# A hybrid attention layer on one core: the split of the last product's weights and the order of joins and drains

### What does this kernel compute?

```python
hn = _rmsnorm(h, pre_norm_gain[layer])
proj = jnp.einsum('bsd,de->bse', hn, w_in[layer])        # 2048 -> 6144
q, k, v, g_a, u_b, g_b = jnp.split(proj, split_at, axis=-1)
y_a = _stick_breaking(heads(q), heads(k), heads(v))      # 8 heads of 128
y_a = y_a.transpose(0, 2, 1, 3).reshape(b, s, D_SB) * jax.nn.silu(g_a)
y_b = _multiscale_pool(u_b, w_pool[layer], pool_scale[layer]) * jax.nn.silu(g_b)
mix = jnp.concatenate([y_a, y_b], axis=-1)
out = jnp.einsum('bse,ed->bsd', mix, w_out[layer])       # 2048 -> 2048
h = h + _rmsnorm(out, post_norm_gain[layer])
```

### Which lines change?

The high parts of kind 5's four weight blocks get a place of their own, the operand of kind 1, which is spent by then. Their splits are issued among those of the four steps ahead, in the order of `SPLIT_ORDER`, and the four steps are run for token tile 0 entire and then for token tile 1. The gains of the first four joined tiles, two means and `join_c12` follow the loop. The residual of token tiles 0 and 1 is loaded in one transfer each to the place of kind 2's operand. Elsewhere, orders are altered: `x_hi`, `x_lo`, `w_hi` and `w_lo` of values step 5 against the spread of the norm's factor, the sums `a_sum4(3)` and `w_sum(0, 6)`, the drains of the values in unit 0, and some of the splits around the end of the last unit.

```diff
+LAST = LATE_OF[5, 0]
+SPLIT_ORDER = list(range(LAST - PAIRS)) + [t for q in range(PAIRS) for t in (LAST - PAIRS + q, LAST + q)]
+SPLIT_AT = {t: n for n, t in enumerate(SPLIT_ORDER)}
...
+        def late_hi(t):
+            if t < LAST:
+                return hi_slot(t)
+            a = OP_AT[1] * OPERAND + (t - LAST) * QUARTER
+            return a_ops[:, a:a + QUARTER]
...  sync
+                if t == LATE_STEPS - 1:
+                    sp.wait_ge(late_done, LATE_OF[2, PAIRS - 1] + 1)
+                    for s in TAIL_ROWS:
+                        sp.dma_start(tail_rows(s, 0, D), x[s]).then_inc(tail_loaded[s], 16)
...  scalar
             square_of(3)
+            x_hi_of(5)
+            w_hi_of(5)
             for i in range(2, V_STEPS):
...
-                    if u == 0 and p < 3:
-                        for s in ((2, 3), (0, 1), (2, 3))[p]:
-                            v_drain(int(p > 0), s)
+                    if u == 0 and p in (1, 3, 4):
+                        for s in {1: (2, 3), 3: (0, 1), 4: (2, 3)}[p]:
+                            v_drain(int(p > 1), s)
...
-            gate_sigmoid(h, 0)
             mix_hi_of(10)
             mix_hi_of(11)
+            gate_sigmoid(h, 0)
...
-            for t in range(LATE_STEPS - 2):
+            for t in range(LAST - 2):
                 late_hi_of(t + 2)
+                if t + 2 >= LAST - PAIRS:
+                    late_hi_of(t + 2 + PAIRS)
...  vector
+            x_lo_of(5)
             dve.wait_ge(rstd_ready, 1)
...
+            w_lo_of(5)
-            for i in range(2, V_STEPS):
+            for i in range(3, V_STEPS):
...
                     w_sum(0, 2)
+                    a_sum4(3)
...
+            o_lo_of(1)
             combine(LAST_UNIT, 6)
             gate_logsig_of(h, 0)
-            o_lo_of(1)
...
-                if t == LATE_OF[4, PAIRS - 1] + 2:
-                    for n in range(4):
-                        rows_gain(*FORM_TILES[n])
-                if t == LATE_OF[4, PAIRS - 1] + 3:
-                    row_mean(2)
-                    row_mean(3)
-                if t == LATE_OF[3, PAIRS - 1] + 1:
-                    join_c12(0)
-                    join_c12(1)
+                if t + 2 >= LAST - PAIRS:
+                    late_lo_of(t + 2 + PAIRS)
+            for n in range(4):
+                rows_gain(*FORM_TILES[n])
+            row_mean(2)
+            row_mean(3)
+            join_c12(0)
+            join_c12(1)
...  tensor
-            for t in range(FORM, LATE_STEPS - 2):
+            for t in range(FORM, LAST):
                 form_step(t)
-            t = LATE_STEPS - 2
-            pe.wait_ge(late_split, t + 1)
-            form_tile(t, 0)
-            pe.wait_ge(late_split, t + 2)
-            form_tile(t + 1, 0).then_inc(c11_done, 1)
-            form_tile(t, 1)
-            form_tile(t + 1, 1).then_inc(c11_done, 1)
+            pe.wait_ge(kept, 2)
+            for i in range(2):
+                for t in range(LAST, LATE_STEPS):
+                    if i == 0:
+                        pe.wait_ge(late_split, SPLIT_AT[t] + 1)
+                    mm = form_tile(t, i)
+                mm.then_inc(c11_done, 1)
```

More of the change, by code:

```diff
@@ L125, in slot_turns @@
         lands(("half", j), half_slot(j))
-    for t in range(LATE_STEPS + 2 * TT):
+    for t in range(LATE_STEPS + 4):
         lands(("late", t), late_slot(t))
@@ L348, in hybrid_layer @@
         c11_done = sem("c11_done")
+        tail_loaded = [sem(f"tail_loaded{s}") for s in TAIL_ROWS]
         POOL_CONSTS = 4
@@ L396, in out_weights_of, with tail_rows @@
             return w_out[KK * dc + q // 2][:, a:a + QUARTER]
+        def tail_rows(s, a, b):
+            return x_rows[:, s * D + a:s * D + b]
         def late_base(t):
@@ L577, in _ @@
             load_late(RAW_SLOTS + 2)
-            for t in range(LATE_SLOTS, LATE_STEPS + 2 * TT):
+            for t in range(LATE_SLOTS, LATE_STEPS + 4):
                 sp.wait_ge(late_done, t - LATE_SLOTS + 1)
                 load_late(t)
+                if t == LATE_STEPS - 1:
+                    sp.wait_ge(late_done, LATE_OF[2, PAIRS - 1] + 1)
+                    for s in TAIL_ROWS:
+                        sp.dma_start(tail_rows(s, 0, D), x[s]).then_inc(tail_loaded[s], 16)
             stored = 0
@@ L685, in _ @@
                             act.activation(rstd_part(to, q), turned_part(q), ACT.Copy).then_inc(rstd_spread, 1)
-                if i + 3 < V_STEPS:
+                if 2 < i < V_STEPS - 3:
                     x_hi_of(i + 3)
-                if i > 2:
+                if i > 3:
                     w_hi_of(i + 2)
@@ L700, in _ @@
                             v_drain(0, 1)
+                            w_hi_of(V_STEPS + 2)
                         for op in (S4, S3, A12, A22):
@@ L825, in _ @@
                         copy_out(u - 1, 6)
-                    if step_of(u, p) + 2 < STEPS:
+                    if 0 < step_of(u, p) - V_STEPS < STEPS - V_STEPS - 2:
                         w_hi_of(step_of(u, p) + 2)
-                    if u == 0 and p < 3:
-                        for s in ((2, 3), (0, 1), (2, 3))[p]:
-                            v_drain(int(p > 0), s)
+                    if u == 0 and p in (1, 3, 4):
+                        for s in {1: (2, 3), 3: (0, 1), 4: (2, 3)}[p]:
+                            v_drain(int(p > 1), s)
                     if r == 0:
@@ L949, in late_hi_of @@
                         act.wait_ge(s_split, 3 * PAIRS)
-                else:
-                    act.wait_ge(late_done, t - HI_SLOTS + 1)
-                act.activation(hi_slot(t), late_raw(t), ACT.Copy).then_inc(late_hi_done, 1)
+                elif t < LAST:
+                    act.wait_ge(late_done, t - HI_SLOTS + 1)
+                else:
+                    act.wait_ge(late_done, LATE_OF[1, PAIRS - 1] + 1)
+                act.activation(late_hi(t), late_raw(t), ACT.Copy).then_inc(late_hi_done, 1)
             def rows_square(s, dc):
@@ L1157, in _ @@
                     if part == 2:
-                        a_sum4(q)
+                        if i < V_STEPS - 1:
+                            a_sum4(q)
+                        else:
+                            w_sum(0, 6)
                         a_lo_of(q, S4)
@@ L1311, in _ @@
                         combine(u - 1, 6)
-                    if p == 0:
+                    if p == 0 and u > 0:
                         w_sum(u, 6)
@@ L1315, in _ @@
                         w_sum(u + 1, 2)
-                    if u == 0 and p < 3:
-                        a_lo_of(3, (S3, A12, A22)[p])
+                    if u == 0 and p in (1, 2):
+                        a_lo_of(3, (S3, A12)[p - 1])
+                    if u == 0 and p == 2:
+                        a_lo_of(3, A22)
                     if u == 0 and p == 1:
@@ L1385, in _ @@
                     if last:
-                        if p in (2, 3):
-                            mix_lo_of(2 * p - 4)
-                            mix_lo_of(2 * p - 3)
+                        if p == 2:
+                            for k in range(4):
+                                mix_lo_of(k)
                         if p == 5:
@@ L1448, in late_lo_of @@
             def late_lo_of(t):
-                dve.wait_ge(late_hi_done, t + 1)
-                dve.tensor_tensor(late_raw(t, True), late_raw(t), hi_slot(t).bitcast(F32),
+                dve.wait_ge(late_hi_done, SPLIT_AT[t] + 1)
+                dve.tensor_tensor(late_raw(t, True), late_raw(t), late_hi(t).bitcast(F32),
                                   ALU.subtract).then_inc(late_split, 1)
@@ L1573, in row_final @@
                 for a, b in final_pieces(s):
-                    t = LATE_STEPS + 2 * n + a // QUARTER
-                    dve.wait_ge(raw_loaded[late_slot(t)], TURN["late", t])
+                    if s in TAIL_ROWS:
+                        dve.wait_ge(tail_loaded[s], 16)
+                        residual = tail_rows(s, a, b)
+                    else:
+                        t = LATE_STEPS + 2 * n + a // QUARTER
+                        dve.wait_ge(raw_loaded[late_slot(t)], TURN["late", t])
+                        residual = late_raw(t)[:, a % QUARTER:a % QUARTER + b - a]
                     rows = rows_part(s, a, b)
-                    dve.scalar_tensor_tensor(rows, rows, out_rstd[:, s:s + 1],
-                                             late_raw(t)[:, a % QUARTER:a % QUARTER + b - a],
+                    dve.scalar_tensor_tensor(rows, rows, out_rstd[:, s:s + 1], residual,
                                              ALU.mult, ALU.add).then_inc(final_done, 1)
@@ L1854, in late_weights @@
                 cols = slice(k * BANK, (k + 1) * BANK)
-                return hi_slot(t)[:, cols], late_raw(t, True)[:, cols]
+                return late_hi(t)[:, cols], late_raw(t, True)[:, cols]
             def plain_step(t):
@@ L1907, in form_step @@
                         pe.wait_ge(joined, 2)
-                    if p == 5:
-                        pe.wait_ge(kept, 2)
```

### What did one profiled run look like?

One profiled execution on the slowest core, in us unless ns is written; L12 is line 12 of the kernel. 1 busy time (PEld: TensorE's weight loads), 2 busy tenths in 40 slices (PEclk: granted clock), 3 DMA queues, 4 the chain that ended last, 5 costly groups with the idle time before them and its releaser, 6 DMA issues.

```text
span 740.0 us, 9850 instructions
## 1 busy us (share of the span) xinstructions
PE 714.3 (97%) x3744; PEld 609.5 (82%) x3744; DVE 581.2 (79%) x729; ACT 432.1 (58%) x570; POOL 70.9 (10%) x93
## 2 busy tenths in 40 slices
PE   6999999999999999999999999999999999999993
PEld 5778878888888898888898888888887888888872
DVE  3499978888798888987897977898887974466667
ACT  4754466656766657666756666665677433243551
POOL 0000000110020110011110011020000000001000
PEclk9999999999999999999999999999999999999997
DMA  8954525666747756657566666656744326467956
GB/s 295 389 154 111 161 73 159 167 172 180 175 114 171 194 149 174 172 153 171 168 143 174 177 151 163 179 122 188 181 151 143 113 70 191 138 192 210 316 192 256
DMA packets 39120, 128.59 MB, mean 174 GB/s; under 512 B 4385, under 2 KB 5409, under 8 KB 38433
## 3 DMA queue, kind: packets, MB, share of 16 engines
q1 hardware_dynamic: 32016, 102.78, 42.0%
q0 software_dynamic: 6912, 25.17, 19.5%
q10 hardware_dynamic: 144, 0.01, 0.0%
HBM read 123.74 MB, written 4.19 MB: 173 GB/s over the span
## 4 chain that ended last, share of the span: by engine, by line
PE 77%; DVE 11%; ACT 5%; issue 3%; DMA 2%; SPq 1%; POOL 1%; DVEq 0%; POOLq 0%; ACTq 0%
PE ps L1733 33%; PE ps L1735 17%; PE ps L1672 8%; PE ps L1673 8%; PE ps L1671 8%; DMA x_rows<-x 2%; DVE raw_lo L1038 2%; DVE mix L1075 1%; PE ps L1763 1%; PE ps L1761 1%; ACT w_hi L618 1%; DVE a_ops L1107 1%; DVE a_ops L1105 1%; DVE mix L1577 1%; DVE a_ops L1290 1%
## 5 line engine op out<-in xcount | busy, mean ns | idle before, releaser
L1733 PE MATMUL ps<-a_ops,w_hi 128*128 128x512 f32 x1120 | 394.4, 396 | 2.5 <-ACT p_neg L716 1.6
L1735 PE MATMUL ps<-a_ops,raw_lo 128*128 128x256 f32 x1120 | 314.0, 280 | 0.0
L1733 PEld LDWEIGHTS ps<-a_ops,w_hi 128*128 128x128 f32 x1120 | 210.0, 187 | 51.3 <-issue 2.4
L1038 DVE TENSOR_TENSOR raw_lo<-raw,w_hi 128x1024 fp32r<-128x1024 f32 x155 | 188.0, 1219 | 33.8 <-ACT w_hi L618 32.5
L1735 PEld LDWEIGHTS ps<-a_ops,raw_lo 128*128 128x128 f32 x1120 | 211.7, 189 | 0.4
L618 ACT ACTIVATE w_hi<-raw 128x1024 fp32r<-128x1024 f32 x155 | 163.4, 1055 | 65.1 <-PE ps L1735 61.4
L1671 PE MATMUL ps<-w_hi,a_ops 128*128 128x512 f32 x176 | 68.8, 391 | 0.8 <-DVE raw_lo L1451 0.8
L1673 PE MATMUL ps<-w_hi,a_ops 128*128 128x512 f32 x176 | 68.7, 390 | 0.0
L1626 POOL DMA_DIRECT2D raw<-w_heads x40 | 34.9, 872 | 306.3 <-DMA raw<-w_heads 298.8
L1451 DVE TENSOR_TENSOR raw_lo<-raw,w_hi 128x1024 fp32r<-128x1024 f32 x27 | 33.1, 1224 | 32.3 <-ACT w_hi L952 32.3
L1672 PE MATMUL ps<-raw_lo,a_ops 128*128 128x512 f32 x136 | 53.0, 389 | 0.0
(11 more groups left out here) (197 smaller groups left out, 996.2 us busy)
## 6 DMA issues: line engine op xcount, KB each, us to landing
raw<-w_heads SPq DMA_DIRECT2D x100, 512.0 KB, 4.7
raw<-w_heads POOLq DMA_DIRECT2D x40, 512.0 KB, 6.9
raw<-w_out SPq DMA_DIRECT2D x35, 512.0 KB, 4.8
raw<-w_v SPq DMA_DIRECT2D x15, 512.0 KB, 10.1
mix<-xT SPq DMA_DIRECT2D x16, 256.0 KB, 10.0
x_rows<-x SPq DMA_DIRECT2D x4, 1024.0 KB, 14.3
raw_more<-w_out SPq DMA_DIRECT2D x6, 512.0 KB, 5.9
out<-mix SPq DMA_DIRECT2D x6, 512.0 KB, 2.7
```

Of the source, the lines that this page charges most:

```text
L1038: dve.tensor_tensor(raw_slot(raw_lo, slot), raw_slot(raw, slot), hi_slot(g).bitcast(F32), ALU.subtract).then_inc(w_split, 1)
L1733: pe.matmul(dst, hi[:, w], a_ops[:, a:a + SEQ], start=k == 0 and p in (0, 1, 5), stop=False, skip_group_check=True)
L1735: mm = pe.matmul(dst[:, HALF:SEQ], lo[:, w], a_ops[:, a:a + HALF], start=False, stop=k == KH - 1, skip_group_check=True)
```

### How fast was the old version?

| | |
|---|---|
| median of 3 runs | 740.51 us |
| profiled execution, its span | 741.75 us, 740.0 us |
| TensorE matmul busy | 714.3 us, 97% |
| VectorE busy | 581.2 us, 79% |
| ScalarE busy | 432.1 us, 58% |
| granted TensorE clock, mean | 0.993 of full speed |
| matmuls' share of the chain that ended last | 77% |

### Faster or slower?

Run time went down by 1.6%.

The changed kernel takes 728.85 us (728.54 to 729.36) against 740.83 us of the kernel before beside it: a ratio of 0.984, 95% interval 0.9822 to 0.9857, some 12.0 us less. The two profiled executions lie 13.1 us apart (spans 740.0 and 726.9 us), since the one of before was 0.9 us above its median; sizes from the two traces are to be read with that in mind.

The account below looks back on a forecast made before the run. TensorE was taken to bound the kernel up to the last products, VectorE at the end. 740.5 - 4.0 (upstream waits) - 4.9 (end) = 731.6 us, 8 times in 10 between 729.6 and 734.2.

Parts of the forecast that it names:

- three waits of TensorE upstream: Values 2.4 us, unit 0 1.6 us, head of the output product 0.7 us: 4.7 us, of which 4.0 were counted.
- splits that leave VectorE's stream at the end: Four kind 5 splits of 1.22 us each leave VectorE's stream between 714.08 and 722.74, ending it about 4.9 us sooner.
- 0.7 us off: Upstream waits: 4.0 counted of 4.7 us, since VectorE is nearly full during the values and part may return later.
- a place to put the splits: VectorE's idle time ahead of the first row finished at the end, 2.40 us just before the first split, takes the splits.
- The case for slower: Two splits between steps make TensorE wait some 1.8 us in each of four; about 743.4 us; chance of slower 0.03.

### Why was the prediction right in its direction and wrong in its size?

The kernel went from 740.83 to 728.85 us because TensorE lost nearly all its waits on the other engines, about 7.3 us ahead of the last product (kind 5), and because VectorE's work behind the joins became 5.9 us shorter. That is 13.2 us for two traces 13.1 us apart; the medians are 12.0 us apart. With the changes to the last product's splits, tiles, joins and loads alone (the end's part) the kernel took 735.84 us, 5.7 us less than before; so 6.3 of the 12.0 us come from the orders further ahead. Put back one at a time, the three groups of these orders cost 4.8 us together by the ratios and 7.2 us by the medians. The forecast was 731.6 us with 729.6 as its lower bound: 4.0 us from three waits of TensorE upstream, and 4.9 us from splits that leave VectorE's stream at the end. Direction and both places were right, both terms too small.

**Upstream, 4.0 us forecast, about 7.3 us in the trace.** Three steps of that term failed.

- It took 0.7 us off "since VectorE is nearly full during the values and a part may come back as a later wait". Nothing came back. With the old order of values step 5 put back alone (its parts split behind the spread of the norm's factor) the kernel took 731.11 us; TensorE fell 2.66 us behind at step 5 and was still 2.48 us behind at its last matmul.
- It named three waits, 4.7 us, and left out the small ones. TensorE waited 0.2 us more in unit 0 and 0.5 us in the last unit, places that the diff touches too. With the orders around the last unit put back alone the kernel took 731.28 us: 1.22 us of loss in the last unit, where the forecast had nothing, and 1.02 us at the head of the output product, where it had 0.7.
- It read the price of a wait as its row's number. Put back, the wait at values step 5, 2.43 us, set TensorE back by 2.66, and two waits in unit 0, 0.41 and 1.64 us, by 2.46 together: some 0.2 us more for each.

The 0.50 us between units 4 and 18 have no edit of the change in their units. Most is one wait of 0.4 us on q_lo that stood at 195 us before; with the end's part alone it had gone from there, and TensorE lost as much again at 537 us, and with the orders around the last unit put back such a wait, of 0.2 us, stood at 419 us. What sets the place of that wait stays open.

**The end, 4.9 us forecast, 5.9 us in the trace.** That VectorE bounds the end was right: the turn of the two token tiles, which makes TensorE deliver tile 0 earlier, was worth only 0.8 us in the trace (without it 729.49 us), while VectorE's low parts moved back behind the joins made the last addition 3.40 us later (732.38 us). What failed is the sum of "four splits of 1.22 us". Of the four, one still stands behind the joins, as the loop of the changed kernel writes its last `late_lo_of` behind `join_second`; so three left, 3.66 us. The rest is the 2.40 us that VectorE sat idle ahead of the first split, waiting for ScalarE's high part, which stood behind the squares of four tiles. The forecast took this idle time for a place to put the splits; it was itself on the path, and went, since the high parts now stand ahead of the squares. 3.66 + 2.40 = 6.06 us, against 5.88 us measured from the first join to the last addition; rows of VectorE overlap a little, and with 1.14 us from one start to the next the sum is 5.82 us. The 3.40 us are shown by a run, the rest by subtraction.

**The case for slower**, two splits for each step making TensorE wait, did not come: TensorE waits for no split of kind 5 at all. VectorE's idle times of 1.5 us in three of these four steps became 0.4 us, and the added splits fitted between. That case's own sum was also off: 734.6 and 8.3 us make 742.9 us, not 743.4.

The Trainium skill advises, in "Perfetto Trace Analysis", section "Optimization Strategy", to take the gaps of the most contended engine within each regime and to ask which wait blocks it. The trace agrees: behind its start TensorE's gaps were 6.9 us in all and went to 0.2 us, and where VectorE was the last to finish, the gap of 2.40 us on VectorE was the one to count.

### What carries over to other kernels?

Where one engine is busy for 97% of the span, add up all its waits in the places that a change touches, the short ones too, and take them in full unless a row shows what will refill them. Where another engine runs out the end, count on its stream the work that leaves it and the idle time in front of that work: the idle time belongs to the path if its releaser is moved as well. An engine that has several jobs in program order holds up the one that is needed first; drains and squares can stand behind a copy that the busiest engine waits for. Here ScalarE's drains, which waited 1.95 us for VectorE, stood in front of such a copy, and TensorE waited 1.64 us.

### What did the runs show of the hardware that was not expected?

A wait of TensorE costs more than the idle time of its row: 2.58 for 2.35 us in the values before, 1.02 for 0.74 us at the head of the output product. For the former the trace before has:

```profile
35.90 0.39 PE L1673 MATMUL ps<-w_hi,x_lo 128*128 128x512 f32 x1
38.64 0.48 PE L1671 MATMUL ps<-w_hi,x_hi 128*128 128x512 f32 x1 [2.35 <-DVE raw_lo L1038]
38.96 0.39 PE L1672 MATMUL ps<-raw_lo,x_hi 128*128 128x512 f32 x1
```

Without a wait these matmuls start 0.23 us apart, but their records last 0.39 us. The idle time is counted from the end of the record in front, so it leaves out 0.16 us of the delay; and the matmul behind the first starts 0.32 us after it instead of 0.23.

The first matmuls start 0.43 us apart and later ones 0.23 us, and the place of the switch differs between executions (10.2 us in the trace before, 12.3 us with the end's part alone), though the granted clock of these microseconds reads 1.00, its higher level, in all. What sets the place stays open. The switch in the trace after:

```profile
10.26 0.63 PE L1735 MATMUL ps<-w_hi,x_lo 128*128 128x512 f32 x1
10.69 0.62 PE L1733 MATMUL ps<-raw_lo,x_hi 128*128 128x512 f32 x1
11.12 0.42 PE L1735 MATMUL ps<-w_hi,x_lo 128*128 128x512 f32 x1
11.38 0.40 PE L1733 MATMUL ps<-raw_lo,x_hi 128*128 128x512 f32 x1
```

Profiled executions differ by up to 1.2 us behind this point. Before, the wait at values step 5 took this up: with the end's part alone TensorE was 1.20 us later than before in step 1 and 0.13 us earlier at step 5, where both wait for the same chain. After the change nothing takes it up, and it goes into the time: without the turn of the tiles TensorE was 0.50 us ahead of the kernel after in step 1 and still 0.46 us ahead at the last matmul.
